# A chunked delta-rule scan on one core: chunk blocks in two homes, level products on four quarters, the inverse turned by identity products, the next pair opened ahead of the outputs

## The chip, the cores and the metric

One core of a Trainium2 chip. The metric is device microseconds of one execution of the whole program; a kernel's time is the median of several executions. Times from the profile are those of one profiled execution.

## The reference, cut to what matters

The program computes a block of an RWKV-7 time mix with a feed-forward part and then a second block with two more layers, for 512 tokens. The change lies in the delta-rule scan of the time mix: 12 heads of 64 columns, each with a 64 x 64 state that is updated token by token.

```python
def delta_rule_scan(r, w, k, v, a, b):
    def step(S, inp):
        r_t, w_t, k_t, v_t, a_t, b_t = inp
        sa = einsum('bhvk,bhk->bhv', S, a_t)
        S = S * w_t[:, :, None, :] + sa[..., None] * b_t[:, :, None, :] + v_t[..., None] * k_t[:, :, None, :]
        return S, einsum('bhvk,bhk->bhv', S, r_t)
...
y = delta_rule_scan(r_h, heads(decay), k_h, v_h, -kk, kk * a_h)
bonus = sum(r_h * k_h * r_k, axis=-1, keepdims=True) * v_h
```

## The kernel before, in words

**Tiling.** The 512 tokens (`T`) are cut into 8 chunks of 64 (`CH`, `NCH`), two to a token tile of 128 rows (`TT` = 4 tiles). The 12 heads go in 6 pairs (`PAIRS`); a pair fills 128 partitions, the even head `e` = 0 in partitions 0 to 63, the odd one in 64 to 127. In a chunk the recurrence becomes matrix products: with the decay folded into a, b, k and r (`ah`, `bh`, `kh`, `rh`), the 64 x 64 blocks a·b, a·k, r·b and r·k are masked, the matrix I - (a·b) is inverted, and from the inverse come `w_u`, the outputs `y` and `q`, and the chunk's step of the state, `g` and `h`. A second part (`Close`) then runs the state through the 8 chunks and finishes the time mix.

**The inverse.** It is built by doubling: `inv_T` starts from the 2 x 2 blocks, and each of 5 levels multiplies the part of a·b that belongs to it (`below`, cut by a mask on GpSimd) from both sides. Per level and head `make_x` gives x = below · inv_T (TensorE; ScalarE copies x out of PSUM), `make_m` gives inv · x (VectorE adds it to `inv_T`), and `make_t` gives its transpose, which VectorE adds to `inv`, so both the inverse and its transpose are kept. Every one of the three is 8 products of 64 x 64 with 64 columns; the two chunks of a token tile sit in the upper and the lower half of partitions and write to the same half, so a product uses one of two quarters of the array.

**Order.** Each engine has its own instruction stream, written out by hand; `Steps` names every step and gives one semaphore to an engine's list, and `wait(eng, name, round)` waits until that step is done. On TensorE the six pairs are written out one after the other (a Python loop), on ScalarE, VectorE and GpSimd they are a loop in hardware. `main(p, prep_next)` holds pair p's work and, between, the preparation of pair p + 1: `square`, `root`, `decays`, `still` on ScalarE; `decay_sum`, `new_key`, `clip`, `unit_key`, `against` (makes `ah`), `bonus` on VectorE; `middles`, `scaled_keys` (makes `b`, `bh`, `kh`), `reader` (makes `rh`) on GpSimd; and the two head sums, `key_norm` (kk_sum) and `bonus_sum` (rk_sum), 128 x 512 products on TensorE. For the first pair this preparation is spread over the last steps of the projection ahead of the scan (`front`, steps 18 to 24).

**One pair on TensorE, before.** `b` (bh by ah and rh, 128 columns, lines 1266 to 1269); the transposes of token tiles 0 and 1 (`turn`, 128 x 128, of ah, bh, kh and v); `ab`; `k` (kh by ah and rh); x of level 1 for both heads; the turns of tiles 2 and 3; then the levels in the order x0, t1 of the level before, x1, m0, t0, m1, with `av` and kk_sum after level 2 and rk_sum after level 5; then `wu0`, `wu1` and `out`, which has six groups of four products for each token tile, each on all four quarters. ScalarE copies `w_u` between wu and out. `b` of the next pair is issued after all of out.

A product helper records all of these on line 1218 (`mm`), transposes on 1228 and the head sums on 1047 and 1052. In the trace an fp32 product shows as two weight loads and two matmuls, a transpose as one of each.

Of the kernel before, what the change touches and what calls it, by code (L numbers as in the profile page):

```python
# [22 lines left out]
P = 128  # L23
# [312 lines left out]
LEVELS = range(1, 6)  # L336
MASK_LEVEL0_T, MASK_BEFORE_T, MASK_UPTO_T = 6, 7, 8
PREP_ACT = ["k_squared", "v_still", "kk_log", "kk_root", "e_pos", "e_neg", "e_prev", "pass"]
PREP_DVE = ["cum", "k_part", "k_new", "kk_clip", "kk", "rk", "ah", "bonus", "rh_kept"]
PREP_POOL = ["mid", "mid_prev", "ends", "passes", "b", "bh", "kh", "rh"]  # L340
PREP_PE = ["kk_sum", "rk_sum"]


def main_steps():
    both = range(2)
# [5 lines left out]
    act = ["tok0", "ab0", "ab1", "tok1", "x0_1", "x1_1", "tok2", "tok3", "x0_2", "x1_2", "a_side", "x0_3", "av", "x1_3", "x0_4", "x1_4",  # L351
           "x0_5", "x1_5", "wu0", "wu1", "h", "y"]
    dve = [f"{n}{e}" for n in ("inv_T", "inv_T_eye", "rb", "inv", "aks") for e in both] + ["m0_1", "t0_1", "m1_1"]
    for lv in range(2, 6):
        dve += [f"t1_{lv - 1}", f"m0_{lv}"] + ([f"t0_{lv}"] if lv < 5 else []) + [f"m1_{lv}"]
    dve += ["g", "q"]
    pool = ["below1_0", "below1_1", "inv_eye0", "inv_eye1"] + [f"below{lv}_{e}" for lv in range(2, 6) for e in both]
    return act, dve, pool, pe
# [75 lines left out]
def front(k, t, block, scan):  # L434
# [113 lines left out]
    def _(act):  # L548
# [39 lines left out]
        for s, (kind, b) in enumerate(groups):  # L588
# [68 lines left out]
            if s == 19:  # L657
                act.wait_ge(shifted, moved.index(groups.index(("rw", 2 * PAIRS))) + 1)
                scan.square(act, 0)
                scan.still(act, 0)  # L660
            if s == 20:
                scan.root(act, 0)
            if s == 21:
                scan.decays(act, 0)

    @block.vector
    def _(dve):
# [25 lines left out]
        for s, (kind, b) in enumerate(groups):  # L693
# [45 lines left out]
            if s == 19:  # L739
                scan.new_key(dve, 0)  # L740
            if s == 20:
                scan.clip(dve, 0)
            if s == 21:
                scan.unit_key(dve, 0)
            if s == 22:
                scan.against(dve, 0)
            if s == 24:
                scan.bonus(dve, 0)

    @block.tensor  # L750
    def _(pe):
# [45 lines left out]
        for s, (kind, b) in enumerate(groups):  # L797
# [83 lines left out]
            if s == 23:  # L881
                scan.bonus_sum(pe, 0)
# [3 lines left out]
Scan = namedtuple("Scan", "square still root decays clip decay_sum new_key unit_key against bonus middles scaled_keys reader key_norm bonus_sum begin_act begin_dve begin_pool begin_pe main act_s dve_p pe_s state temps")  # L886


def scan_chunks(k, t, passes, mix):
# [6 lines left out]
    rk_sum, kh = sq, kn  # L896
# [3 lines left out]
    def two(name, shape):  # L900
# [4 lines left out]
    tok = t.place("tok", [P, TT, 4, P])  # L905
    at_ab = t.next_place
    ab, inv, x = (two(s, [TT, CH]) for s in ("ab", "inv", "x"))
# [3 lines left out]
    a_av, w_u = t.place("a_av", [P, 2, TT, P]), two("w_u", [TT, P])  # L911
    bank_x, bank_m, bank_t = ((e, e + 3) for e in range(3))
# [4 lines left out]
        (PREP_ACT, PREP_DVE, PREP_POOL, PREP_PE)))  # L917

# [19 lines left out]
    def twos(bank):  # L938
        return ps[:, bank, :].rearrange("p (q w t) -> p q w t", q=TT, w=2)

    def by_parity(tile):
        return tile.rearrange("p (q c k) -> p c q k", c=2, k=HD)

    def out_halves(first, half):

        return ps[:, first:first + 2, half * TT * CH:(half + 1) * TT * CH].rearrange("p c (q k) -> p c q k", q=TT)

    OUT_Q, OUT_G, OUT_Y, OUT_H = (0, 0), (0, 1), (3, 0), (3, 1)
    mids = per_chunk(cum)[:, :, CH // 2 - 1:CH // 2]

    def square(act, p):
        pe_p.wait(act, "rk_sum", p, 1)
        act_p.did("k_squared", act.activation(sq, blk(slab, SLAB_K + p), ACT.Square, scale=col(cols["rw_k_k"], p)))

    def still(act, p):
        pe_s.wait(act, "turn3", p, 1)
        dve_p.wait(act, "bonus", p, 1)
        act_p.did("v_still", act.copy(v_st[:], blk(slab, SLAB_V + p)))
# [7 lines left out]
    def decays(act, p):  # L966
        pool_p.wait(act, "mid", p)
        dve_p.wait(act, "rh_kept", p, 1)
        act_p.did("e_pos", act.activation(e_pos, mid, ACT.Exp, scale=-LOG_DECAY))
        pool_p.wait(act, "mid_prev", p)  # L970
        act_p.wait(act, "e_pos", p)
        act_p.did("e_neg", act.activation(mid, mid, ACT.Exp, scale=LOG_DECAY))
        act_p.did("e_prev", act.activation(prev, prev, ACT.Exp, scale=-LOG_DECAY))
        pool_p.wait(act, "passes", p)
# [11 lines left out]
    def new_key(dve, p):  # L986
        pe_s.wait(dve, "turn3", p, 1)
# [6 lines left out]
    def unit_key(dve, p):  # L994
# [4 lines left out]
        pe_p.wait(dve, "kk_sum", p)  # L999
        dve_p.wait(dve, "k_new", p)  # L1000
        dve_p.did("rk", dve.scalar_tensor_tensor(rk_sum[:], blk(slab, SLAB_R + p), col(cols["rw_r_k"], p), kn, ALU.mult, ALU.mult))

    def against(dve, p):
        act_p.wait(dve, "e_prev", p)
        dve_p.wait(dve, "kk", p)
        pe_s.wait(dve, "turn3", p, 1)
        dve_p.did("ah", dve.scalar_tensor_tensor(ah, kk, -1.0, prev, ALU.mult, ALU.mult))

    def bonus(dve, p):
        pe_p.wait(dve, "rk_sum", p)  # L1010
        act_p.wait(dve, "v_still", p)
        dve_p.did("bonus", dve.tensor_tensor(blk(slab, SLAB_V + p), ps[:, 7, :], v_st[:], ALU.mult))
# [17 lines left out]
    def scaled_keys(pool, p):  # L1030
        dve_p.wait(pool, "kk", p)
        pe_s.wait(pool, "turn3", p, 1)
# [3 lines left out]
        pool_p.did("bh", pool.tensor_tensor(bh[:], bh[:], mid, ALU.mult))  # L1036
        dve_p.wait(pool, "rk", p)
        pool_p.did("kh", pool.tensor_tensor(kh[:], kn, mid, ALU.mult))

    def reader(pool, p):  # L1040
        act_p.wait(pool, "e_pos", p)
        pool_p.did("rh", pool.tensor_tensor(rh, blk(slab, SLAB_R + p), e_pos, ALU.mult))

    def key_norm(pe, p):
        act_p.wait(pe, "k_squared", p)
        dve_p.wait(pe, "bonus", p, 1)
        pe_p.did("kk_sum", pe.matmul(ps[:, 7, :], k.head_ones[:], sq, start=True, stop=True))

    def bonus_sum(pe, p):
        dve_p.wait(pe, "kk_clip", p)  # L1050
        dve_p.wait(pe, "rk", p)
        pe_p.did("rk_sum", pe.matmul(ps[:, 7, :], k.head_ones[:], rk_sum[:], start=True, stop=True))

    def begin_act(act):
        act_s.begin(act)
        act_p.begin(act)

    def begin_dve(dve):
        dve_s.begin(dve)
        dve_p.begin(dve)  # L1060

    def begin_pool(pool):
        pool_s.begin(pool)
        pool_p.begin(pool)

    def begin_pe(pe):
        pe_s.begin(pe)
        pe_p.begin(pe)

    def main(block, close):  # L1070

        @block.scalar
        def _(act):
            def main(p, prep_next):
                def keep_tok(q):
                    pe_s.wait(act, f"turn{q}", p)
                    act_s.did(f"tok{q}", act.copy(tok[:, q, :, :], ps[:, 6 + q % 2, :].rearrange("p (n t) -> p n t", n=4)))

                def keep_x(e, lv):
                    pe_s.wait(act, f"x{e}_{lv}", p)  # L1080
                    act_s.did(f"x{e}_{lv}", act.copy(x[e][:], low(bank_x[e])))
# [3 lines left out]
                keep_tok(0)  # L1085
                for e in range(2):
                    pe_s.wait(act, "ab", p)
                    pool_s.wait(act, f"below5_{e}", p, 1)
                    act_s.did(f"ab{e}", act.copy(ab[e][:], low(bank_x[e])))
                keep_tok(1)  # L1090
                keep_x(0, 1)
                keep_x(1, 1)
                keep_tok(2)
                keep_tok(3)
                keep_x(0, 2)
                keep_x(1, 2)
                act_s.wait(act, "tok3", p)
                act_s.did("a_side", act.copy(a_av[:, :, :, 0:HD], tok[:, :, 0, :].rearrange("p q (e c) -> p e q c", e=2)))
# [4 lines left out]
                keep_x(0, 3)  # L1103
                pe_s.wait(act, "av", p)
                act_s.did("av", act.copy(a_av[:, :, :, HD:P], ps[:, 6, :].rearrange("p (e q v) -> p e q v", e=2, q=TT)))
                keep_x(1, 3)
                keep_x(0, 4)
                if prep_next:
                    root(act, p + 1)
                keep_x(1, 4)  # L1110
                keep_x(0, 5)
                keep_x(1, 5)
                if prep_next:
                    decays(act, p + 1)
                for e in range(2):
                    pe_s.wait(act, f"wu{e}", p)
                    act_s.did(f"wu{e}", act.copy(w_u[e][:], ps[:, bank_t[e], :].rearrange("p (q c) -> p q c", q=TT)))
                pe_s.wait(act, "out", p)
                act_s.did("h", act.copy(by_parity(blk(rate, p)), out_halves(*OUT_H)))
                act_s.did("y", act.copy(by_parity(blk(slab, SLAB_K + p)), out_halves(*OUT_Y)))  # L1120

            with act.Fori(0, PAIRS - 1) as p:
# [5 lines left out]
        def _(dve):  # L1128
            def main(p, prep_next):
                def add_m(e, lv):  # L1130
                    pe_s.wait(dve, f"m{e}_{lv}", p)
                    dve_s.wait(dve, f"m{e}_{lv - 1}" if lv > 1 else f"inv_T_eye{e}", p)
                    dve_s.did(f"m{e}_{lv}", dve.tensor_tensor(inv_T[e][:], low(bank_m[e]), inv_T[e][:], ALU.add))

                def add_t(e, lv):
                    pe_s.wait(dve, f"t{e}_{lv}", p)
                    dve_s.did(f"t{e}_{lv}", dve.tensor_tensor(inv[e][:], low(bank_t[e]), inv[e][:], ALU.add))

                for e in range(2):
                    pe_s.wait(dve, "b", p)  # L1140
# [2220 lines left out]
```

## Time and profile before

| | |
|---|---|
| median of 3 runs | 1949.79 us (1948.95 to 1953.14) |
| span of the profiled execution | 1949.5 us, 32648 instructions |
| TensorE busy | 1872.8 us, 96%, 13677 matmuls and as many weight loads |
| VectorE, ScalarE, GpSimd busy | 923.3, 741.2, 235.6 us |
| granted TensorE clock, mean | 0.986 |
| DMA, mean | 76 GB/s |

The profiled execution's own time is its span, from the first to the last instruction of the program. The scan of the six pairs lies between 192.96 us (the first `b`) and 373.20 us (the last output product); the projection with the weight products is ahead of it, `Close` behind it. "Busy" is the time in which at least one instruction of the engine ran. Matmuls are pipelined, so the rate of a group is read from where the next group starts, not from the length that is shown. The word in brackets at a row's end is the idle time ahead of it and what ended it; "issue" means that the trace shows nothing for which the engine waited.

### The profile page before, as it was taken

How to read it: one execution, taken by the hardware profiler on the slowest of the kernel's cores; microseconds unless marked ns; L12 is line 12 of the kernel's file. 1: busy time of each engine (PE TensorE's matmuls, PEld its weight loads, DVE VectorE, ACT ScalarE, POOL GpSimd, SP SyncE). 2: the span in 40 equal slices, each digit the busy share in tenths (PEclk: the TensorE clock that was granted, in tenths of full speed). 3: DMA queues.
4: the chain of work that ended last, by engine and by line, in shares of the span. 5: the costliest groups of instructions: out<-in, count | busy, mean ns of one | idle time of the engine just before them, and what ended most of it. 6: DMA issues, size and time to landing. Idle time of an engine off the chain costs nothing. (4 is left out here: it accounts for less than half of the span.)

```text
span 1949.5 us, 32648 instructions
## 1 busy us (share of the span) xinstructions
PE 1872.8 (96%) x13677; PEld 1529.4 (78%) x13677; DVE 923.3 (47%) x1380; ACT 741.2 (38%) x1208; POOL 235.6 (12%) x295
## 2 busy tenths in 40 slices
PE   7999989889999999999999899999999999999998
PEld 6777877757888888778866688888888888888888
DVE  4446766555433444466368564343322763433223
ACT  6633444343321232245358453322222552222222
POOL 4012656410000000000124100000130000000000
PEclk9999999999999999999989999999999999999999
DMA  5222000012322322362100213223233113232222
GB/s 183 87 80 72 4 3 3 12 44 89 106 87 90 105 87 87 99 125 87 44 1 2 66 66 108 87 91 104 75 112 95 52 63 102 87 107 77 87 92 71
DMA packets 152069, 147.97 MB, mean 76 GB/s; under 512 B 13533, under 2 KB 149883, under 8 KB 151931
## 3 DMA queue, kind: packets, MB, share of 16 engines
q1 hardware_dynamic: 151804, 145.91, 23.8%
q8 instruction: 109, 1.79, 0.4%
q14 instruction: 30, 0.24, 0.0%
q10 hardware_dynamic: 126, 0.04, 0.0%
HBM read 143.84 MB, written 2.10 MB: 75 GB/s over the span
## 5 line engine op out<-in xcount | busy, mean ns | idle before, releaser
L243 DVE TENSOR_TENSOR weight_low<-weight_ring,weight_high 128x2048 fp32r<-128x2048 f32 (+2 forms) x141 | 301.1, 2135 | 482.6 <-ACT weight_high L234 482.5
L234 ACT CAST weight_high<-weight_ring 128x2048 fp32r<-128x2048 f32 (+2 forms) x141 | 249.9, 1773 | 320.6 <-PE psum L263 320.0
L261 PE MATMUL psum<-tail_operand_high,weight_high 128*128 128x512 f32 (+1 forms) x768 | 292.9, 381 | 8.6 <-DVE tail_operand_low L2815 7.9
L263 PE MATMUL psum<-tail_operand_high,weight_low 128*128 128x512 f32 (+1 forms) x768 | 290.7, 378 | 0.0
L262 PE MATMUL psum<-tail_operand_low,weight_high 128*128 128x512 f32 (+1 forms) x768 | 290.7, 378 | 0.0
L261 PE MATMUL psum<-tail_hidden_high,weight_high 128*128 128x512 f32 (+1 forms) x520 | 183.2, 352 | 2.5 <-DVE tail_hidden_low L3290 2.5
L263 PE MATMUL psum<-tail_hidden_high,weight_low 128*128 128x512 f32 (+1 forms) x520 | 182.7, 351 | 0.0
L262 PE MATMUL psum<-tail_hidden_low,weight_high 128*128 128x512 f32 (+1 forms) x520 | 182.6, 351 | 0.0
L261 PEld LDWEIGHTS psum<-tail_operand_high,weight_high 128*128 128x128 f32 x768 | 145.7, 190 | 39.9 <-issue 5.9
L262 PEld LDWEIGHTS psum<-tail_operand_low,weight_high 128*128 128x128 f32 x768 | 145.8, 190 | 29.8 <-issue 0.5
L263 PEld LDWEIGHTS psum<-tail_operand_high,weight_low 128*128 128x128 f32 x768 | 145.8, 190 | 29.4
L261 PE MATMUL psum<-middle_operand_high,weight_high 128*128 128x512 f32 (+1 forms) x392 | 156.2, 398 | 0.8 <-DVE middle_part L1782 0.8
L263 PE MATMUL psum<-middle_operand_high,weight_low 128*128 128x512 f32 (+1 forms) x392 | 155.3, 396 | 0.0
L262 PE MATMUL psum<-middle_operand_low,weight_high 128*128 128x512 f32 (+1 forms) x392 | 155.3, 396 | 0.0
L261 PE MATMUL psum<-middle_hidden_high,weight_high 128*128 128x512 f32 x320 | 128.0, 400 | 5.2 <-DVE middle_hidden_low L1658 5.2
L263 PE MATMUL psum<-middle_hidden_high,weight_low 128*128 128x512 f32 x320 | 127.8, 399 | 0.0
L262 PE MATMUL psum<-middle_hidden_low,weight_high 128*128 128x512 f32 x320 | 127.8, 399 | 0.0
L261 PEld LDWEIGHTS psum<-tail_hidden_high,weight_high 128*128 128x128 f32 x520 | 98.4, 189 | 17.4 <-issue 2.7
L262 PEld LDWEIGHTS psum<-tail_hidden_low,weight_high 128*128 128x128 f32 x520 | 98.3, 189 | 14.6
L263 PEld LDWEIGHTS psum<-tail_hidden_high,weight_low 128*128 128x128 f32 x520 | 98.3, 189 | 14.4
L2916 ACT CAST tail_hidden_high<-tail_gate 128x512 fp32r<-128x512 f32 x44 | 27.3, 621 | 162.1 <-DVE tail_gate L2944 162.1
L261 PEld LDWEIGHTS psum<-middle_operand_high,weight_high 128*128 128x128 f32 (+1 forms) x392 | 73.4, 187 | 19.7 <-DVE middle_part L1782 1.2
(441 smaller groups left out, 3140.0 us busy)
## 6 DMA issues: line engine op xcount, KB each, us to landing
weight_ring<-in_w_ff SPq DMA_DIRECT2D x32, 1024.0 KB, 5.2
weight_ring<-in_ffn_w_gate SPq DMA_DIRECT2D x22, 1024.0 KB, 5.1
weight_ring<-in_ffn_w_up SPq DMA_DIRECT2D x22, 1024.0 KB, 5.1
weight_ring<-in_ffn_w_down SPq DMA_DIRECT2D x16, 768.0 KB, 4.4
weight_ring<-in_rw_in SPq DMA_DIRECT2D x11, 1024.0 KB, 5.1
weight_ring<-in_ffn_w_down SPq DMA_DIRECT2D x16, 640.0 KB, 3.9
weight_ring<-in_attn_w_in SPq DMA_DIRECT2D x9, 1024.0 KB, 5.4
weight_ring<-in_w_out SPq DMA_DIRECT2D x4, 1024.0 KB, 5.0
```

What stands on the lines that cost most here:

```text
L234: act.copy(self.w_hi[:, slot, 0:n], self.ring[:, slot, 0:n]).then_inc(self.panel_high, 1)
L243: dve.tensor_tensor(self.w_lo[:, slot, 0:n], self.ring[:, slot, 0:n], self.w_hi[:, slot, 0:n], ALU.subtract).then_inc(self.panel_low, 1)
L261: pe.matmul(out, w_hi, x_hi, start=start, stop=False)
L262: pe.matmul(out, w_hi, x_lo, start=False, stop=False)
L263: return pe.matmul(out, w_lo, x_hi, start=False, stop=stop)
L2916: act.copy(t.hidden_hi[:, i - 1 + m, :], gate[:, at, :]).then_inc(high, 1)
```

## The change

**Two homes.** A chunk's 64 x 64 blocks are no longer all kept in the half of partitions where its tokens sit. Some (`ab`, `inv_T`, `below`, `a_av`) stay by token tile and chunk parity, the others (`rb`, `aks`, the turned copies `tok_b`, `tok_k`, `tok_v`, `w_u`) are kept by half of the sequence; the products lead from one home to the other, so that upper and lower rows and columns all occur.

**Level products.** `make_x` gives x in the other home, and in the same group the transpose of `inv_T` by products with a 64 x 64 identity; ScalarE copies both in one copy of 512 columns (`x_inv`). `make_m` multiplies the two. `make_t`, the kept `inv`, its masks and its adds are gone.

**Turns.** The 16 transposes become four groups of 16 products with the identity (`turn_v`, `turn_b`, `turn_k`, `turn_a`), spread over the levels.

**Opening.** `b` is split: bh by ah (`b`) and ah by bh (`ab`) of pair p + 1 are issued between wu and the outputs of pair p (`opening`), and so are the first masks on VectorE, the two copies of `ab` on ScalarE and the first level's cuts on GpSimd; bh by rh (`rb`) is issued at the head of the pair. The outputs are in two parts: `read` (what `g` and `q` need) and `out`.

**Preparation.** It is dealt out anew: on VectorE `bonus` and `against` stand ahead of the last add of head 0, `bonus_key` (rk) between the last adds of the two heads, and `keep_reader` after `q`; ScalarE's four decays are spread over levels 3 to 5; rk_sum belongs to its own pair's main part and is not in `front`. In the last pair ScalarE splits the next weight panel at the head of the pair instead of in the middle.

```diff
 def main_steps():
-    pe = ["b", "turn0", "turn1", "ab", "k", "x0_1", "x1_1", "turn2", "turn3", "m0_1", "t0_1", "m1_1"]
-    for lv in range(2, 6):
-        pe += [f"x0_{lv}", f"t1_{lv - 1}", f"x1_{lv}", f"m0_{lv}"] + ([f"t0_{lv}"] if lv < 5 else []) + [f"m1_{lv}"]
-        pe += ["av"] if lv == 2 else []
-    pe += ["wu0", "wu1", "out"]
+    pe = ["rb", "x0_1", "x1_1", "m0_1", "turn_v", "x0_2", "m1_1", "x1_2", "m0_2", "k", "x0_3", "m1_2", "turn_b", "x1_3", "m0_3",
+          "turn_k", "x0_4", "m1_3", "av", "x1_4", "m0_4", "turn_a", "x0_5", "m1_4", "rk_sum", "x1_5", "m0_5", "m1_5",
+          "wu0", "wu1", "read", "out"]
...
+            def opening(p):
+                dve_p.wait(pe, "ah", p)
+                pool_p.wait(pe, "bh", p)
+                act_s.wait(pe, "av", p, 1)
+                for q in range(TT):
+                    for e, c in quads:
+                        last = mm(ps[halves[c], BANK_E[e], at(q)], bh[halves[e], chunk(q, c)], ah[halves[e], chunk(q, c)])
+                pe_o.did("b", last)
+                act_s.wait(pe, "wu0", p, 1)
...
                 def make_x(e, lv):
...
-                    for q in range(TT):
-                        for cs in halves:
-                            last = mm(ps[cs, bank_x[e], q * CH:(q + 1) * CH], below[e][cs, lv - 1, q, :], inv_T[e][cs, q, :])
+                    for r in range(2):
+                        for c, g in quads:
+                            q = 2 * g + r
+                            mm(ps[halves[g], BANK_X[e] + c, at(r)], below[e][halves[c], lv - 1, q, :], inv_T[e][halves[c], q, :])
+                    for r in range(2):
+                        for c, g in quads:
+                            last = mm(ps[halves[g], BANK_X[e] + c, at(2 + r)], inv_T[e][halves[c], 2 * g + r, :], k.eye64[halves[c], :])
                     pe_s.did(f"x{e}_{lv}", last)
 
                 def make_m(e, lv):
                     act_s.wait(pe, f"x{e}_{lv}", p)
...
+                    for r in range(2):
+                        for g, c in quads:
+                            s = 2 * r + c
+                            last = mm(ps[halves[c], BANK_X[e] + g, at(r, first=TT * CH)], x_inv[e][halves[g], 1, s, :], x_inv[e][halves[g], 0, s, :])
                     pe_s.did(f"m{e}_{lv}", last)
 
-                def make_t(e, lv):
...
+                def turn(name, src):
+                    for s in range(TT):
+                        for e, g in quads:
+                            last = mm(ps[halves[g], BANK_E2[e], at(s)], src[halves[e], chunk(2 * g + s // 2, s % 2)], k.eye64[halves[e], :])
+                    pe_s.did(f"turn_{name}", last)
...
@@ VectorE, main @@
+                add_m(1, 4)
+                pe_s.wait(dve, "rk_sum", p)
+                act_p.wait(dve, "v_still", p)
+                dve_s.did("bonus", dve.tensor_tensor(blk(slab, SLAB_V + p), ps[:, 7, :], v_st[:], ALU.mult))
                 if prep_next:
                     against(dve, p + 1)
+                add_m(0, 5)
+                if prep_next:
+                    bonus_key(dve, p + 1)
+                add_m(1, 5)
+                if prep_next:
+                    opening(p + 1)
+                pe_s.wait(dve, "read", p)
```

## Rows read from the trace of the kernel before

**Rows 1.** Stretches: us; busy PE, PEld, DVE, ACT, POOL (instructions); clock; DMA share; GB/s.

```profile
192.96:373.20 180.24, 161.09 (x4917) 142.69 (x4916) 119.61 (x226) 81.21 (x173) 114.57 (x120) 1.00 0.02 6
376.00:395.00 19.00, 14.88 (x322) 11.52 (x323) 9.97 (x18) 2.53 (x5) 0.00 (x0) 1.00 0.01 3
409.00:415.00 6.00, 5.09 (x12) 4.06 (x13) 4.91 (x8) 3.68 (x8) 0.00 (x0) 0.50 0.01 3
```

**Rows 2.** TensorE in order of time, one pair: start us, us, instruction, count.

```profile
234.74 1.10 PE L1218 MATMUL psum<-scan_tok,scan_aks 64*64 64x64 f32 x32
235.77 1.12 PE L1047 MATMUL psum<-mixer_mixed,head_ones 128*128 128x512 f32 x2
...
237.34 0.63 PE L1218 MATMUL psum<-scan_inv,scan_x 64*64 64x64 f32 x16
237.81 0.63 PE L1218 MATMUL psum<-scan_inv_T,scan_below 64*64 64x64 f32 x16
...
247.50 1.96 PE L1218 MATMUL psum<-scan_a_av,scan_inv_T 64*64 64x128 f32 x32
```

**Rows 3.** TensorE in order of time: four-quarter groups, a stop, a hole after the scan.

```profile
192.96 1.10 PE L1218 MATMUL psum<-front_ar,front_bh 64*64 64x128 f32 x32
...
250.24 0.46 PE L1218 MATMUL psum<-scan_rb,scan_w_u 64*64 64x64 f32 x16 [0.78 <-ACT scan_w_u L1117]
...
250.96 0.44 PE L1218 MATMUL psum<-scan_rb,scan_w_u 64*64 64x64 f32 x16
...
287.99 1.08 PE L1218 MATMUL psum<-front_ar,mixer_mixed 64*64 64x128 f32 x26 [0.17 <-issue]
...
409.91 0.76 PE L261 MATMUL psum<-middle_hidden_high,weight_high 128*128 128x512 f32 x1 [5.15 <-DVE middle_hidden_low L1658]
```

**Rows 4.** DMA queues in the scan, 192.96 to 373.20: packets, MB, share of 16.

```profile
q8 instruction: 39, 0.64, 1.4%
```

**Rows 5.** The line of the waits, in the scan: count, ns, first and last.

```profile
L330 PEldq EVENT_SEMAPHORE  x173: 51/51/1549, 193.2 to 372.9; - x173
```

**Rows 6.** Who waited for whom, 190 to 345: us, times, longest.

```profile
PE psum L1218 <- issue: 3.5, 5, 1.1
```

**Rows 7.** Stretches of some 128 matmuls each; columns as in rows 1.

```profile
312.51:315.39 2.88, 2.35 (x144) 2.10 (x137) 0.99 (x3) 0.81 (x2) 0.00 (x0) 1.00 0.02 6
284.15:287.99 3.84, 3.67 (x128) 3.09 (x127) 2.73 (x7) 2.41 (x5) 0.00 (x0) 1.00 0.02 4
345.25:348.82 3.57, 3.57 (x128) 3.12 (x127) 2.37 (x6) 1.66 (x3) 0.00 (x0) 1.00 0.02 5
358.02:362.19 4.17, 4.05 (x128) 3.88 (x127) 2.16 (x5) 2.70 (x5) 4.02 (x4) 1.00 0.02 4
348.82:354.19 5.37, 5.00 (x126) 4.41 (x127) 4.39 (x9) 2.96 (x7) 4.86 (x7) 1.00 0.09 18
```

**Rows 8.** DMA from 284.15 to 288, in 40 slices, and its instruction queue.

```profile
GB/s 0 0 0 0 0 0 0 0 0 0 0 170 0 0 0 0 0 0 0 0 0 0 0 0 0 0 0 0 0 0 0 0 0 0 0 0 0 0 0 0
...
q8 instruction: 1, 0.02, 2.0%
```

**Rows 9.** VectorE's groups in the scan: count, busy us, mean ns, idle before.

```profile
L1137 DVE TENSOR_TENSOR scan_inv<-psum,scan_inv 128x256 f32<-128x256 f32 x48 | 20.3, 422 | 6.2 <-PE psum L1218 5.7
L1149 DVE TENSOR_TENSOR scan_inv<-scan_ab,first_block_chunk_masks 128x256 f32<-128x256 f32 x12 | 8.7, 766 | 0.1
...
L1007 DVE SCALAR_TENSOR_TENSOR front_ar<-mixer_mixed,rwkv_slab 128x512 f32<-128x512 f32 x5 | 6.3, 1254 | 0.3
...
L1001 DVE SCALAR_TENSOR_TENSOR mixer_mixed<-rwkv_slab,columns_a,mixer_mixed 128x512 f32<-128x512 f32 x5 | 3.7, 745 | 0.0
...
L1012 DVE TENSOR_TENSOR rwkv_slab<-psum,mixer_mixed 128x512 f32 x5 | 3.4, 678 | 0.0
```

**Rows 10.** ScalarE's groups in the scan: columns as in rows 9.

```profile
L1081 ACT COPY scan_x<-psum 128x256 f32<-128x256 f32 x60 | 22.3, 371 | 55.6 <-PE psum L1218 55.2
L1077 ACT COPY scan_tok<-psum 128x512 f32<-128x512 f32 x24 | 13.6, 592 | 3.2 <-PE psum L1228 3.2
```

More of the change, by code:

```diff
@@ L663, in _ @@
             if s == 21:
-                scan.decays(act, 0)
+                for part in scan.decays:
+                    part(act, 0)
+                scan.still(act, 0)
     @block.vector
@@ L1083, in main @@
                 if prep_next:
                     square(act, p + 1)
[L1085 to L1090, printed above, removed]
+                else:
+                    close.split_panel(act)
                 keep_x(0, 1)
                 keep_x(1, 1)
-                keep_tok(2)
@@ L1265, in main @@
-                act_s.wait(pe, "wu1", p, 1)
-                for q in range(TT):
-                    for e, rows, c, cs in quads:
-                        last = mm(ps[cs, bank_t[e], q * P:(q + 1) * P], bh[rows, chunk(q, c)], ar[rows, :, chunk(q, c)])
-                pe_s.did("b", last)
-                if p == 0:
-                    t.banks_free(pe, 1)
-                act_p.wait(pe, "v_still", p)
-                dve_p.wait(pe, "bonus", p)
-                act_s.wait(pe, "av", p, 1)
-                turn(0)
@@ new lines, in main @@
+                dve_s.wait(pe, "rb1", p)
+                for s in range(TT):
+                    for e, g in quads:
+                        n = chunk(2 * g + s // 2, s % 2)
+                        last = mm(ps[halves[g], BANK_E[e], at(s, P)], kh[halves[e], n], ar[halves[e], :, n])
+                pe_s.did("k", last)
+                make_x(0, 3)
+                make_m(1, 2)
+                if prep_next:
+                    dve_p.wait(pe, "kk_clip", p + 1)
+                turn("b", bh)
@@ new lines, in main @@
+                make_x(1, 3)
+                make_m(0, 3)
+                act_s.wait(pe, "tok_b", p)
+                turn("k", kh)
+                make_x(0, 4)
+                make_m(1, 3)
+                dve_s.wait(pe, "aks1", p)
+                for r in range(2):
+                    for e in range(2):
+                        for g, c in quads:
+                            s = 2 * r + c
+                            last = mm(ps[halves[c], BANK_E[g], at(2 * r + e)], aks[e][halves[g], s, 0, :], tok_v[halves[g], s, halves[e]])
@@ new lines, in main @@
+                pe_s.did("rk_sum", pe.matmul(ps[:, 7, :], k.head_ones[:], rk, start=True, stop=True))
+                make_x(1, 5)
+                make_m(0, 5)
+                make_m(1, 5)
+                act_s.wait(pe, "av", p)
+                dve_s.wait(pe, "bonus", p)
+                make_wu(0, BANK_E2)
+                make_wu(1, (0, 1))
+                if prep_next:
+                    opening(p + 1)
+                w, u = slice(0, HD), slice(HD, P)
+                where = [(s, e, g) for s in range(TT) for e, g in quads]
@@ L1383, in tables @@
         pool.tensor_tensor(self.centre_of, self.k.ident[:], self.mean_of, ALU.subtract).then_inc(self.meant, 1)
+        self.scan.dve_s.wait(pool, "bonus", PAIRS - 1)
         for p in range(PAIRS):
@@ L1424, in pe @@
         pe.wait_ge(self.landed, 16)
-        self.scan.act_s.wait(pe, "av", PAIRS - 1)
+        self.scan.act_s.wait(pe, "wu0", PAIRS - 1)
         for i in range(2):
```

439 lines of the change are left out of this document (220 added, 219 removed).

## The prediction

> **What bounds the kernel now.** I read the stretches first, then TensorE's order of time in one pair of heads, then the queue that brings instructions, then the other engines. The scan of the six pairs takes 180.24 us of the 1949.5 us span, 30.0 us a pair, and TensorE is busy in 161.09 of them while VectorE, ScalarE and GpSimd are busy 119.61, 81.21 and 114.57 us [rows 1]: the reader is to see that only TensorE is near full. Nothing later runs beside the scan, so what it loses the kernel loses.
>
> Why is TensorE full? A level product on two quarters of the array (16 matmul instructions, which are 8 fp32 products) follows the one before after 0.47 us, 58 ns a product [rows 2]. The output products, on all four quarters, go from one token tile to the next in 0.72 us with 24 products, 30 ns each [rows 3]. So four quarters work twice as fast as two, and before is slow per product. That is the engine's side.
>
> The other side is the supply of instructions. In the scan one queue brings 39 packets with 0.64 MB, 16.4 KB each [rows 4]. TensorE ran 4917 matmuls, 4916 weight loads [rows 1] and 173 waits [rows 5] there, 10,006 in all, 256 to a packet. I call 256 instructions a line. TensorE stops with no releaser but "issue" five times, 3.5 us in all [rows 6], and every such stop stands on a line's border: the stretches of [rows 7] run from border to border and hold some 128 matmuls each. A line seems to be asked for when TensorE enters the line before it: from 284.15, where it enters one, the next packet moves at slice 11 of 40 (1.1 us later), for 2.0% of 16 queues times 3.85 us, 1.2 us, and lands near 286.5; the first instruction of the new line runs at 287.99 after a stop of 0.17 [rows 3, 8]. So a line that TensorE eats too fast costs ask, move and arrival, 1.1 + 1.2 + 1.5 = 3.8 us. Five lines in which it was held at the end, and began without a head start, lasted 3.57 to 4.17 us, 3.85 in the mean (three of them stand); the shortest with a head start lasted 2.88 [rows 7]. Over all 39 a packet moves for 1.4% x 16 x 180.24 / 39 = 1.04 us [rows 4], less than the 1.2 in the held ones, so I put a held line at 3.7 us, between 3.5 and 3.85. The present scan takes 180.24 / 39.1 = 4.6 us a line: the supply binds it only in places, but its level loop (two quarters, 32 instructions in 0.47 us, 256 in 3.7) already goes at just that rate.
>
> The Trainium skill's page "Advanced Engine Details and Errata", section "ISA Cache", gives a line of 16 KB or 256 instructions and "Only 2 cache lines!", and also 128 KB for TensorE. The trace agrees on the line (16.4 KB [rows 4]) and on one line ahead; eight lines ahead, as 128 KB would hold, it doesn't show, since TensorE stops at a border while one packet is on its way. With eight lines the sum would be that of the first rival.
>
> **The change part by part.** *Instructions.* Each fp32 product is two loads and two matmuls; a transpose by the identity is one of each. Before, a pair has 402 products (b, ab, k 48, levels 224, av and wu 32, outputs 96, two head sums) and 16 transposes: 402 x 4 + 32 = 1640. After, b, ab, rb, k 64; x 160 (half of them turn the inverse by the identity), m 80; turns 64 instead of 16 transposes; av, wu 32; outputs 96; sums 2: 498 x 4 = 1992. With some 18 waits a pair (I count them in the new order; two go into one instruction) 2010, for six pairs 12,055, 47.1 lines.
>
> *TensorE's own time.* x 160 x 30 ns = 4.8, m 2.4, turns 1.9, b + ab + rb 1.6, k 1.05 (row of 128 columns, 1.10 less overlap [rows 3]), av 0.5 (1.03 on two quarters [rows 2]), wu 1.05 (from 1.96), outputs 2.9, sums 2.1 [rows 2]: 18.3 us a pair, where before it was 161.09 / 6 = 26.8. That gain of 8.5 us a pair is real on the engine. But 18.3 us is 2.3 us a line, and a line arrives each 3.7. So: 47.1 x 3.7 = **174.3 us** (164.9 at 3.5, 181.3 at 3.85).
>
> *Other engines.* The change drops 48 adds of the second inverse and its masks on VectorE (20.3 + 8.7 us [rows 9]); the copy of x grows from 256 to 512 columns, from 371 ns to about the 592 of the token copy [rows 10], + 13.3 us on ScalarE. VectorE then needs (119.61 - 29) / 6 = 15 us a pair, ScalarE (81.21 + 13.3) / 6 = 16, GpSimd no more than its present 19 [rows 1]: all under 29 us. The round of one level (x 0.48, copy 0.59, m 0.24, add 0.42, about 0.3 after each matmul group) is 2.3 us for two half-levels of some 165 instructions, which the supply brings in 4.7. Level waits therefore hide under it at nothing; without it they would cost about 0.3 us a half-level, 3 us a pair.
>
> *The end of the levels.* VectorE now does `bonus`, then `ah` of the next pair, then the last add of head 0, then `rk`, then that of head 1. `bonus` waits for rk_sum. Behind it: 0.68 + 1.25 + 0.42 + 0.75 + 0.42 [rows 9] and some 0.3 of handing over, 3.8 us until wu1 may start; wu and the opening of the next pair stand queued on TensorE behind that add. In the same time TensorE has x1_5, m0_5, m1_5 and wu0, 160 instructions, 2.3 us of supply. If rk_sum (1.12 us), that chain and wu1 (0.53) lie in one line, it lasts 5.9 us with the 60 instructions that are left, 2.2 more than 3.7; if a border falls inside, a part is absorbed by the next line, down to nothing. I take 1.5 us, nearer to the full price, for five pairs: **7.5** (0 to 11). The sixth opens nothing.
>
> *Opening early.* b, ab, their masks and the first level's cuts go beside the outputs, which last 384 instructions or 1.5 lines; the former wait of 0.78 ahead of the outputs [rows 3] lies inside the lines that I count, gone or not. First opening and first cuts: 0.5. In the last pair ScalarE splits the panel at the head instead of the middle: x0_1's copy is late by up to 1 us, and the hole at the former place closes: 0.5 (-0.5 to 1).
>
> *Front.* One head sum leaves it, and TensorE is full there: -1.1 (row of 1.12 [rows 2]; 0 if another engine were late).
>
> Sum: 174.3 + 7.5 + 1.0 = 182.8 against 180.2, +2.6; with the front +1.5. The profiled span of 1949.5 lies 0.3 under the median 1949.79 of the runs, so the time is **1951 us**. Own range, 3.5 with a tail of 0.5 to 3.85 with 2.2: 1937 to 1962.
>
> **The rivals.** *The engine decides, not the supply (1901 us).* If lines come in time, a pair takes 18.3 us plus 3 us of level waits and the tail's rest, near 22; six pairs save 6 x 8 = 48. The Trainium skill's "TensorEngine Tiling (Array Packing)", section "Theoretical Speedup", points there: up to 2x for a dimension of 64. The trace agrees on the rate (30 against 58 ns) but only in bursts that end in a stop at a border. For: five stops in 39 lines are few. Against: each dense burst longer than a line has one.
>
> *Slower: the tail lies at the head of a line (1967 us).* If TensorE stands waiting just after it enters a line, the next packet is asked for late; from 348.82 it waited so, and that line lasted 5.37 us [rows 7]. Then each of five pairs pays 2.2 + 1.1, and held lines 3.85: 181.3 + 16.5 + 1 - 1.1 against 180.2. It decides if the wait for `m0_5` begins within the first dozens of a line's instructions. For: the wait is long and comes each pair. Against: borders move by 218 instructions a pair, so it can hit some pairs only.
>
> *Slower clock (1998 us).* TensorE will be busy 61% with a hole in each line. At 1.2 GHz 18.3 us become 36.6 and the pair 38. For: after a hole of 5.15 us [rows 3] the granted clock was 0.50, the level of 1.2 GHz. Against: with 14.88 of 19 us busy it stayed at 1.00, 2.4 GHz [rows 1].
>
> *The four quarters don't run side by side here.* Then x, m and turns cost 58 ns, TensorE 26.7 us a pair, still under 29 of supply: 1951 to 1955, so its chance lies in the forecast's. The time would not tell; the spacing of the groups would.
>
> **How the numbers follow.** A difference under 0.2% (3.9 us) can't be told from none. Forecast 0.60: of it 0.13 faster, 0.25 no change, 0.22 slower. Engine decides 0.16, faster. Tail at the head 0.17 and clock 0.05, slower. Other 0.02, split. Faster 0.30, same 0.26, slower 0.44. The range takes the own range, the tail's case, and a part of the way to the engine's: 1932 to 1968.
>
> **What would show it.** Right: some 47 packets of instructions in the scan; "issue" as TensorE's largest releaser; border-to-border stretches of 3.5 to 3.9 us with matmul groups inside them at half their former spacing; TensorE busy near 110 us of 180; a wait for the last adds ahead of wu. Wrong: packets closer than 3 us for many lines on end, or two in flight; then the scan would be near 130 us. If holes are there but end on VectorE's adds rather than issue, the tail was mis-sized, not the supply.

## The result, and the profile after

The changed kernel takes 1953.25 us (median; 1948.95 to 1956.46), the kernel before 1949.1 on the same chip: ratio 1.0019, 95% interval 1.0011 to 1.0028. The forecast was 1951, no change; what came is slower by 0.2%, at the edge of what the prediction calls no difference. The stretch of the scan in the profiled execution, from the first product of the opening to the first product behind it, and the stretch from there to the next layer (columns as in [rows 1]):

```profile
189.20:376.89 187.69, 133.07 (x5975) 112.45 (x5974) 97.46 (x169) 90.11 (x167) 95.16 (x107) 0.96 0.02 6
376.89:413.54 36.65, 26.66 (x350) 16.29 (x349) 19.63 (x33) 14.76 (x25) 10.61 (x8) 0.97 0.01 2
```

Against [rows 1] the reader is to see three things. TensorE's busy time fell by 28 us, VectorE's by 22, GpSimd's by 19 (ScalarE's rose by 9): the change did make the work smaller. TensorE's instructions rose from 10,006 to 5975 + 5974 + 108 waits = 12,057. And the stretch is 7.45 us longer; since it begins 3.76 us earlier, its end, and with it the next layer, is 3.6 us later. That is the loss in the scan. The spans of the two profiled executions, 1949.5 and 1950.7 us, lie only 1.2 apart, because what stands behind the scan, the same work in both kernels, took 2.4 us less in the second. In all the profiles here it takes 1571 to 1578 us, so a few microseconds are better read from the scan than from the program's time.

The waits counted, the queue that brings instructions, and what TensorE waited for in the scan (us, times, longest; [rows 4 to 6] before):

```profile
L330 PEldq EVENT_SEMAPHORE  x108: 51/51/51, 192.7 to 376.4; - x108
```

```profile
q8 instruction: 47, 0.77, 1.7%
```

```profile
PE psum L1247 <- issue: 38.3, 35, 1.9
PE psum L1247 <- DVE scan_inv_T L1161: 8.3, 28, 1.3
```

"Issue", TensorE idle with nothing that the profile shows to wait for, grew to 38.3 us; before it was 3.5 in the 155 us of [rows 6] and 4.7 in the whole scan. Where it lies is seen in TensorE's order of time over one line of instructions:

```profile
250.49 0.27 PE L1247 MATMUL psum<-scan_tok_b,scan_w_u 64*64 64x64 f32 x1 [1.36 <-issue]
...
252.17 0.33 PE L1247 MATMUL psum<-scan_tok_v,scan_tok_k 64*64 64x64 f32 x8
252.29 0.29 PE L1247 MATMUL psum<-scan_w_u,scan_tok_b 64*64 64x64 f32 x7
253.94 0.27 PE L1247 MATMUL psum<-scan_w_u,scan_tok_b 64*64 64x64 f32 x1 [1.36 <-issue]
```

Groups of eight matmuls follow each other in 0.12 us, as on four quarters before [rows 3]; 128 of them are through in 1.9 us; then the engine stands still until 253.94, in the middle of a group: there the next 256 instructions begin. The line lasted 3.45 us, and for 1.36 of it TensorE stood still.

### The profile page after: what moved, and what is told of

It reads as the page before. It is cut to its first block and busy times, and to the rows that moved or that the text cites. A ratio compares the mean times of both kernels' runs of the same rounds, so it can differ in the third digit from the quotient of the medians.

```text
span 1950.7 us, 34554 instructions
## 1 busy us (share of the span) xinstructions
PE 1837.5 (94%) x14733; PEld 1492.5 (77%) x14733; DVE 899.5 (46%) x1320; ACT 750.1 (38%) x1202; POOL 219.5 (11%) x283
```

## The experiments

Theory S: TensorE gets its instructions in lines of 256 that cost 3.5 to 3.9 us each, and the changed scan is its number of lines. Rivals: TensorE's own time or the waits of the levels hold it; the tail on VectorE does. Each run was timed beside the kernel before, whose medians were 1948.97 to 1950.31; "+" and "-" are against the median of the changed kernel, which was not run again beside them. The intervals are some 2 us to either side, so differences under 3 us say little.

**More instructions, little work** (e1_extra)

```
                 last = mm(... src[halves[e], chunk(2 * g + s // 2, s % 2)], k.eye64[halves[e], :])
+        for _ in range(0 if name == "v" else 8):
+            for e, g in quads:
+                last = mm(ps[halves[g], BANK_E2[e], 4 * CH:4 * CH + 1], k.eye64[halves[e], :], k.eye64[halves[e], 0:1])
```

> Based on the changed kernel; 64 more products a pair of heads, each one column wide, behind the products of the turns b and k, into a PSUM column that nothing reads: 256 more instructions a pair, next to no array time. Supply theory (a line of 256 instructions each 3.7 us): one line more a pair, six in all, 22 us slower, 18 to 25; six more packets of instructions in the scan. Rival (TensorE's own time or the latency of the levels decides): 64 x 15 ns or less of array time a pair, at most 6 us slower.

1982.79 us, ratio 1.0166 (1.0150 to 1.0182), +29.5; the scan 213.39 us, 25.7 more, with 53 packets instead of 47. As theory S has it, with 4.3 us a line. But the rival was priced too low: the 29 such products of this row (58 matmuls, two to a product) took 1.03 us, so 64 are some 2 us of array time a pair, not under 1, and the granted clock of the scan fell from 0.96 to 0.86. TensorE's busy time rose by 27 us, as much as the scan. Alone this run does not decide.

```profile
239.67 1.03 PE L1247 MATMUL psum<-first_block_eye 64*64 64x1 f32 x58 [1.81 <-issue]
```

**More work, no instructions** (e2_wide)

```
-   mm(ps[halves[g], BANK_E2[e], at(s)], src[halves[e], chunk(...)], k.eye64[halves[e], :])
+   mm(wider(ps[halves[g], BANK_E2[e]], s), src[halves[e], chunk(...)], twice(e))    # two identities, 128 columns
... (the same for the turn of a and the identity half of x)
```

> Based on the changed kernel; the four turns and the identity half of x multiply by two identities side by side, 128 columns instead of 64, the second 64 columns written where the next product overwrites them or nothing reads: as many instructions as before, but 144 products a pair take twice their array time, some 29 ns more each, 4.2 us a pair, 25 us in six. Supply theory: the added time fills holes at the borders of lines; 0 to 6 us slower, and the idle time of TensorE that ends on issue falls by about as much as its busy time grows. Rival (TensorE's own time decides): 20 to 25 us slower.

1951.91 us, ratio 1.0016 (1.0006 to 1.0025), -1.3: nothing. The stretch of the scan and its largest wait:

```profile
189.31:375.78 186.47, 148.02 (x5976) 126.96 (x5975) 97.30 (x169) 90.91 (x167) 94.55 (x107) 0.99 0.02 6
```

```profile
PE psum L1247 <- issue: 26.4, 30, 1.9
```

TensorE is busy 15 us more, its weight loads 15 us more (126.96 after 112.45), idle on issue 12 us less, and the scan no longer, at a granted clock of 0.99 after 0.96. So neither its own time nor its weight loads hold the changed scan.

**Fewer instructions by wider products** (e3_turns, e4_x, e5_both)

```
-   for e, g in quads:                                         # a turn: 16 products
-       last = mm(ps[halves[g], BANK_E2[e], at(s)], src[halves[e], chunk(...)], k.eye64[halves[e], :])
+   last = mm(ps[:, BANK_E2[0], at(s, P)], src[:, at(s, P)], k.ident[:])             # 4 products
...
-   for c, g in quads:                                         # identity half of x: 8 products
-       last = mm(ps[halves[g], BANK_X[e] + c, at(2 + r)], inv_T[e][halves[c], 2 * g + r, :], k.eye64[halves[c], :])
+   last = mm(ps[:, BANK_X[e] + r, P:2 * P], inv_T[e][:, 2 * r:2 * r + 2, :]..., k.ident[:])   # 2 products
```

> Based on the changed kernel; each turn of a 128 x 512 operand by four 128 x 128 products with the identity instead of sixteen of 64 x 64 (for that v, b and k keep the chunks that go to the same place of the two homes side by side, which costs VectorE two instructions for one at k and the bonus key): 48 products less a pair, 192 instructions, 0.75 lines, while the array time of a turn grows from 0.47 to some 0.86 us. Supply theory: 4.5 lines less in all, 17 us faster, 13 to 20. Rival (TensorE's own time or the levels' latency decides): 4 turns x 0.39 us more a pair, up to 9 us slower, or no change.

> Based on the changed kernel; the identity half of each x by two 128 x 128 products instead of eight of 64 x 64 (the inverse's tiles are kept in another order for that): 60 products less for each pair's ten x, 240 instructions, 0.94 lines; the array time of that half grows from 0.24 to some 0.43 us, on the path of each level. Supply theory: 5.6 lines less in all, 21 us faster, 16 to 24. Rival (the engine's time or the latency of the levels decides): 10 x 0.19 us a pair, up to 12 us slower.

> Based on the changed kernel; the turns and the identity half of x both by 128 x 128 products, as in the two kernels before that did one of them: 432 instructions a pair less, 10.1 lines in all. Each alone took four to six lines away and gave some 2 us of the scan. Theory A (the supply is not alone: right under it lies the chain of the levels on TensorE, x of one head, m of the other, add, x of the other, which took 2.2 us a half-level with the longer x): again next to nothing, 0 to 6 us faster than the changed kernel. Theory B (the supply alone decides, and the two single kernels lost their gain to borders that fell badly): 25 to 38 us faster.

1953.13, 1952.68 and 1966.76 us; ratios 1.0018 (1.0005 to 1.0030), 1.0014 (1.0004 to 1.0024) and 1.0093 (1.0078 to 1.0108). With 42, 41 and 37 packets, none gained against the changed kernel, and both together lost 13.5 us. What theory S expected failed on all three, and theory A on the last. TensorE's order of time in e4 shows what I had mis-sized:

```profile
265.57 0.46 PE L1253 MATMUL psum<-scan_inv_T,scan_below 64*64 64x64 f32 x16 [0.26 <-POOL scan_below L1226]
265.96 0.71 PE L1253 MATMUL psum<-identity,scan_inv_T 128*128 128x128 f32 x4
266.60 0.46 PE L1253 MATMUL psum<-scan_x_inv 64*64 64x64 f32 x16
266.88 0.65 PE L1253 MATMUL psum<-first_block_eye,mixer_mixed 64*64 64x64 f32 x32
267.79 0.46 PE L1253 MATMUL psum<-scan_inv_T,scan_below 64*64 64x64 f32 x16 [0.26 <-DVE scan_inv_T L1167]
```

An x takes 265.57 to 266.60, 1.03 us, where the changed kernel took 0.49 (275.21 to 275.70 in the fence on the tail below). I had reckoned 0.19 more; with the changes from 64 x 64 to 128 x 128 and back it is 0.54, on the path of each of ten half-levels: 5.4 us a pair against 0.94 lines, 3.5 us, saved. How much of it is the change of size, and how much the product itself, was not separated. These kernels take supply away and put TensorE time in its place (145, 159 and 172 us busy, after 133), so they neither bear theory S out nor refute it. That e5 is slower with ten lines less shows that a second limit stands close under the supply. I read it as m, add, x of the other head (266.60 to 267.79, 1.19 us) and the x between, but the prices don't close: by them e4 should have lost 11 us, and it lost nothing.

**The order of the levels** (e9_order, e10_both_order)

```
-   x(0, lv)  m(1, lv - 1)  turn  x(1, lv)  m(0, lv)          # in words; PE's order
+   x(0, lv)  x(1, lv)  turn or sum  m(0, lv)  m(1, lv)
...
-   against; add_m(0, 5); bonus_key; add_m(1, 5)               # VectorE's tail
+   add_m(0, 5); add_m(1, 5); against; bonus; bonus_key
...
-   make_wu(0, BANK_E2)    make_wu(1, (0, 1))
+   make_wu(0, (0, 1))     make_wu(1, (2, 3))
```

> Based on the changed kernel, the products as they are; the order within a level is x of head 0, x of head 1, m of head 0, m of head 1, with turns and sums between x and m, instead of x0, m1, x1, m0; VectorE's preparation of the next pair stands behind the add of head 1; w and u go to the banks of x, so that they don't wait for the bonus, whose sum stands behind the last m; kh of the next pair is made behind its first cuts. As many instructions. Theory A (supply and chain are about equally long): -6 to +4 us, since the supply still holds it. Theory C (the chain of the levels decides, the stops on issue are filled-in waiting): 15 us faster or more.

> Based on the changed kernel; both sets of 128 x 128 products and the new order of the levels together: 1578 instructions a pair, 6.2 lines, and a level of some 2.5 us for both heads where the old order takes 4.4. Theory A: only both together give a gain, 6.2 lines x 3.7 = 23 us a pair, or TensorE's own 22 us; scan 135 to 155 us, 30 to 50 us faster than the changed kernel. Theory B or C: about what the better of the two parts gives alone.

1948.93 us, ratio 0.9997 (0.9988 to 1.0006), -4.3, the scan 183.00 us with 47 packets: theory A's "-6 to +4". Waits for the adds fell from 8.3 to 3.9 us, the stops on issue were still 32.9 (38.3 in the changed kernel):

```profile
190.59:373.59 183.00, 134.90 (x5976) 113.22 (x5975) 98.84 (x169) 87.11 (x167) 91.54 (x105) 0.95 0.03 6
```

```profile
PE psum L1250 <- issue: 32.9, 29, 2.0
```

With the wide products 1948.68 us, 1.0001 (0.9992 to 1.0010), scan 181.36 with 37 packets: theory A expected 30 to 50 us and failed. What came is what theories B and C had been given, no more than the better part alone; but B had failed in e5 and C in e9, so none of the three fits all of these runs. One level there, 258.81 to 263.13:

```profile
258.81 0.46 PE L1266 MATMUL psum<-scan_inv_T,scan_below 64*64 64x64 f32 x16 [0.50 <-DVE scan_inv_T L1180]
259.21 0.71 PE L1266 MATMUL psum<-identity,scan_inv_T 128*128 128x128 f32 x4
...
260.79 1.02 PE L1071 MATMUL psum<-mixer_mixed,head_ones 128*128 128x512 f32 x2
261.74 0.46 PE L1266 MATMUL psum<-scan_x_inv 64*64 64x64 f32 x16
262.02 1.06 PE L1266 MATMUL psum<-front_ar,mixer_mixed 64*64 64x128 f32 x32
```

After its first wait each group begins when the one before is done: here TensorE's own work, longer by the wide products as in e4, fills the level.

**Fewer instructions, no added work** (e11_stream, e13_shared), the runs that decide, both on e9's order. In e11 the identity half of x is changed in the same way as the turns, and nothing is transposed, so it computes other values. e13 computes everything; with its turns of a and b made one with other products, these turns and their copies on ScalarE also move from the levels to the opening and the head of the pair, which e11 does not do.

```
-   for s in range(TT):                                                       # e11: a turn, 16 products -> 4
-       for e, g in quads: mm(ps[halves[g], BANK_E2[e], at(s)], src[halves[e], chunk(...)], k.eye64[halves[e], :])
+   for e, g in quads: mm(ps[halves[g], BANK_E2[e], IN_X], k.eye64[halves[e], :], src[halves[e], at(g, 2 * P)])
...
-   mm(ps[halves[g], BANK_E[e], at(s)], bh[halves[e], n], rh[halves[e], n])   # e13: rb and turn of b in one
+   mm(beside(ps[halves[g], BANK_E[e]], s), bh[halves[e], n], with_eye(halves[e], T + HD + n.start))
-   mm(ps[halves[e], g, at(s)], w_u[e][halves[g], s, w], rb[e][halves[g], s, :])
-   mm(ps[halves[e], g, at(TT + s)], w_u[e][halves[g], s, w], tok_b[halves[g], s, halves[e]])
+   mm(beside(ps[halves[e], g], s), w_u[e][halves[g], s, w], tok_rb[halves[g], 0:3:2, e, s, :])
```

> Based on the kernel with the new order of the levels (x0, x1, m0, m1), whose scan took 182.8 us with 47.1 lines. Here the identity is the fixed operand in the turns and in the identity half of x, and the data stream through it in products of 256 and 128 columns: as many columns, 88 products a pair less, 352 instructions, 8.25 lines in all. It leaves out the transposition of these operands, so what follows is computed from other numbers. It takes instructions away without the longer 128 x 128 products. Supply theory: 38.8 lines of 3.7 to 4.2 us, scan 144 to 163 us, 20 to 39 us faster than with the order alone. Rival (the scan is held by the work and the waits around the products, whatever their instructions): scan over 176 us, at most 6 faster.

> Based on the same order; the whole computation, with products that have the same fixed operand made one: bh with rh and the identity side by side (rb and the turn of b), ah with bh and the identity (ab and the turn of a), w with rb and the token form of b (G and Q); for that bh, identity, rh and ah lie in one tile, the token form of b, the inverse and rb in another. 48 products a pair less, 192 instructions, 4.5 lines in all, with the same columns and fewer weight loads, so no array time is added. Supply theory: 17 us faster than the order alone, 12 to 18, near 1932. Rival: no change, 1944 to 1951.

1924.49 us, ratio 0.9870 (0.9853 to 0.9886), 24.4 under e9; and 1935.39 us, ratio 0.9927 (0.9913 to 0.9941), 13.5 under e9. Both inside what theory S expected. The scans of e11 and e13, each with its packets and its stops (e9's stand above):

```profile
189.24:348.96 159.72, 129.70 (x4920) 100.87 (x4919) 98.33 (x169) 86.73 (x167) 92.00 (x105) 0.97 0.02 7
```

```profile
q8 instruction: 39, 0.64, 1.7%
```

```profile
PE psum L1250 <- issue: 14.6, 17, 1.7
```

```profile
192.05:360.08 168.03, 130.37 (x5400) 109.36 (x5399) 99.95 (x169) 87.94 (x167) 90.72 (x105) 0.97 0.03 7
```

```profile
q8 instruction: 43, 0.70, 1.8%
```

```profile
PE psum L1252 <- issue: 22.5, 23, 1.4
```

TensorE's busy time lies 5 us under e9's 134.90 (e2 had 15 us more of it for nothing), the other engines' are much the same. The scan fell from 183.00 by 23.3 and 15.0 us, of which stops on issue are 18.3 and 10.4. For 8.25 and 4.5 lines less that is 2.8 and 3.3 us a line; why not 3.7 isn't shown. e13 is faster than both kernels.

**The tail, and the opening** (e6_tail, e7_late)

```
-   against(dve, p + 1); add_m(0, 5); bonus_key(dve, p + 1); add_m(1, 5)      # e6, on VectorE
+   add_m(0, 5); add_m(1, 5); against(dve, p + 1); bonus_key(dve, p + 1)
...
-   opening(p + 1)                                                            # e7, on TensorE: ahead of the outputs
    ... outputs ...
+   opening(p + 1)                                                            # behind them; ScalarE, VectorE likewise
```

> Based on the changed kernel; on VectorE the next pair's ah and rk stand behind the last adds of both heads instead of between them, so that wu waits for bonus and the two adds alone. Tail as the prediction has it (1.5 us a pair for the work between the adds): 4 to 7 us faster. Rival (the wait is hidden under the next line of instructions, or moves on to the next pair's opening, which waits for ah): no change, -2 to +2.

> Based on the changed kernel with its own order of levels; the next pair's opening (b, ab, their masks and copies) stands behind this pair's outputs on TensorE, ScalarE and VectorE again. As many instructions. If opening early is worth something: the masks of b (four operations, some 2 us) and the first cuts are late at x of level 1, where only ab and rb, 0.9 us, cover them; 1.3 us a pair, 4 to 8 us slower. If the supply hides it: within 2 us.

e6: 1954.17 us, ratio 1.0026 (1.0015 to 1.0036), +0.9: the rival. VectorE there:

```profile
307.44 0.68 DVE L1191 TENSOR_TENSOR rwkv_slab<-psum,mixer_mixed 128x512 f32 x1
308.93 0.42 DVE L1161 TENSOR_TENSOR scan_inv_T<-psum,scan_inv_T 128x256 f32<-128x256 f32 x1 [0.82 <-PE psum L1246]
309.86 0.43 DVE L1161 TENSOR_TENSOR scan_inv_T<-psum,scan_inv_T 128x256 f32<-128x256 f32 x1 [0.51 <-PE psum L1246]
```

With the work between the adds gone, VectorE waits for TensorE in its place: that work had been free. e7: 1958.23 us, ratio 1.0037 (1.0025 to 1.0050), +5.0 by the medians, inside "4 to 8 slower", though only 3.5 by the ratios; its scan took 193.58, 5.9 more. After the late opening x of level 1 waits for VectorE's masks. So opening ahead of the output is worth some 3 to 6 us.

```profile
261.10 0.30 PE L1246 MATMUL psum<-scan_inv_T,scan_below 64*64 64x64 f32 x5 [0.84 <-DVE scan_rb L1165]
```

**The same dose in the kernel before** (e14_before_extra)

```
+   for _ in range(8):                                    # ahead of each turn of four transposes
+       for cs in halves:
+           mm(ps[cs, 6 + q % 2, 0:1], k.eye64[cs, :], k.eye64[cs, 0:1])
    for n, src in enumerate((ah, bh, kh, v_st)):
```

> Based on the kernel before the change: 64 more products of one column a pair, 16 ahead of each of the four turns, 256 instructions a pair, the same dose that made the changed kernel 29 us slower. If the kernel before is held by its products and waits and the supply only touches it (39.1 lines in 180.2 us, 4.6 us a line): 45.1 lines x 3.7 = 167 us of supply still fit under 180; part of the dose shows where a line already ends in a stop, 3 to 12 us slower. Rival (the supply holds it as it holds the changed kernel, each line at its full price): 22 to 29 us slower.

1989.08 us, ratio 1.0196 (1.0178 to 1.0214), 40 us more: both numbers missed. The stops on issue hardly grew (5.2 us after 4.7), so the supply is not what it paid; TensorE's busy time grew by 40.8 us from 161.09 [rows 1], as much as the scan. The scan, two groups of 16 of the added products, what follows them, and the clock of that stretch:

```profile
192.76:413.37 220.61, 201.88 (x5686) 181.94 (x5685) 117.43 (x226) 82.08 (x173) 110.95 (x120) 0.91 0.02 5
```

```profile
236.35 1.05 PE L1218 MATMUL psum<-first_block_eye 64*64 64x1 f32 x32
...
238.27 1.87 PE L1218 MATMUL psum<-first_block_eye 64*64 64x1 f32 x32
...
241.12 1.12 PE L1218 MATMUL psum<-scan_x,scan_inv 64*64 64x64 f32 x16
242.03 1.06 PE L1218 MATMUL psum<-scan_inv,scan_x 64*64 64x64 f32 x16
```

```profile
236.00:246.00 10.00, 10.00 (x206) 9.31 (x206) 3.25 (x6) 2.41 (x7) 9.67 (x14) 0.66 0.01 3
```

On two quarters such a product costs some 60 ns with one column, as one of 64 does [rows 2]: in this pair three groups of 1.0 us and one of 1.8 are 4.8 us; then four level groups follow each other in 0.84 instead of 0.47 us at a clock partly at its lower level, 1.5 more. That is 6.3 of the 7.0 us that a pair grew (30.5 to 37.5, from one wu to the next). So the kernel before was held by TensorE's time. It is this that the change took away, and the supply, which a line of before (180.24 / 39 = 4.6 us) still covered, came up in its place.

## Why the prediction was right

*Instructions and lines: right.* 12,055 and 47.1 lines were predicted; 12,057 and 47 packets came.

*The line: a term mis-sized by 0.1 us.* From 187.69 take 2.4 for the first opening and 5.8 for the tails (both below): 179.4 us for 47.1 lines, 3.81 each where I took 3.7, inside 3.5 to 3.85. That is 5.1 us more. Half-clock is in it: from 299 to 305 the granted clock was 0.50, the level of 1.2 GHz, and the line begun at 297.64 lasted 4.64 us.

```profile
299.00:301.00 2.00, 2.00 (x81) 1.99 (x79) 0.59 (x2) 1.72 (x4) 0.00 (x0) 0.50 0.04 8
```

*TensorE's own time: mis-sized, but right that it doesn't matter.* I had 110 us busy and it was 133; part of that is the half-clock, the rest was not taken apart. e2 added to it for nothing. The first rival (1901 us) failed there; its rate was right, an x of 16 products in 0.49 us.

*The tail: right size, wrong cause.* The lines at the ends of the five pairs, those that begin at 210.16, 241.83, 273.58, 302.28 and 334.57, lasted 4.45 to 5.22 us, 5.8 us in all above the median line of 3.80 (the longest has half-clock in it); I had 7.5. But e6 shows that ah and rk between the adds are not the reason. VectorE's order of time in one tail:

```profile
304.18 0.92 DVE L993 SCALAR_TENSOR_TENSOR mixer_mixed<-rwkv_lw_rate,rwkv_slab 128x512 f32 x1
305.24 1.53 DVE L995 SCALAR_TENSOR_TENSOR mixer_mixed<-mixer_mixed,columns_a,rwkv_slab 128x512 f32<-128x512 f32 x1
306.70 0.41 DVE L1161 TENSOR_TENSOR scan_inv_T<-psum,scan_inv_T 128x256 f32<-128x256 f32 x1
307.16 0.69 DVE L1191 TENSOR_TENSOR rwkv_slab<-psum,mixer_mixed 128x512 f32 x1
307.76 0.68 DVE L1012 SCALAR_TENSOR_TENSOR front_ar<-mixer_mixed,rwkv_slab 128x512 f32<-128x512 f32 x1
```

The last x waits for the add at 306.70, and that stands behind the two operations of the new key, 2.5 us, which my chain of the tail did not hold. But TensorE stood still for it only 0.37 us here, 0.19 in the line from 273.58 and 1.29 in the one from 334.57, so it isn't shown that the new key makes up the tail. `ah` itself took 0.68 us, not the 1.25 of [rows 9].

In some of these lines the tail costs the supply as my second rival described, in a milder form. (The line of 5.37 us that I had given as its sign is none: TensorE was busy for 5.00 of it [rows 7].) In the line that begins at 273.58 TensorE first runs a sum and then waits:

```profile
273.58 0.39 PE L1247 MATMUL psum<-scan_x_inv 64*64 64x64 f32 x10 [1.14 <-issue]
273.90 1.13 PE L1372 MATMUL psum<-first_block_k_mem_T,head_ones 128*128 128x512 f32 x2
275.21 0.46 PE L1247 MATMUL psum<-scan_inv_T,scan_below 64*64 64x64 f32 x16 [0.19 <-DVE scan_inv_T L1161]
275.46 0.44 PE L1247 MATMUL psum<-first_block_eye,scan_inv_T 64*64 64x64 f32 x16
275.70 0.44 PE L1247 MATMUL psum<-scan_x_inv 64*64 64x64 f32 x16
```

The DMA's busy share in 40 slices, first of 250.48 to 253.95, then of this line, 273.58 to 278.78:

```profile
DMA  0000000000006000000000000000000000000000
```

```profile
DMA  0000000000000000000000400000000000000000
```

The next packet moves at slice 12 of 0.087 us, 1.0 us after the border, in the first, and at slice 22 of 0.13 us, 2.9 us after it, in the second, and that line lasted 5.19 us. Counted over all the scan's lines, eight had their packet 1.9 to 2.9 us after the border; they lasted 4.45 to 5.19 us, 8.0 us in all above the median line, and only two of them are among the five tails. All eight began slowly, with 22 to 85 instructions in the first microsecond (138 in the line of 250.48), behind a head sum, the product `k` or a wait; but four lines that began as slowly (214.60, 302.28, 307.50, 339.46) had their packet at 1.05 to 1.27 us, so a slow start goes with a late packet without deciding it alone. The Trainium skill's page "Advanced Engine Details and Errata", section "ISA Cache", says "Only 2 cache lines!"; the trace agrees that no more than the next line is on its way.

*Front: right in sum, not in place.* The scan began 3.76 us earlier, not 1.1; but rb of the first pair waits for the opening's masks, which stand behind VectorE's work for the front:

```profile
189.71 0.65 PE L1247 MATMUL psum<-front_bh,front_ar 64*64 64x64 f32 x32
192.80 1.01 PE L1247 MATMUL psum<-front_ar,front_bh 64*64 64x64 f32 x32 [2.44 <-DVE scan_inv_T L1149]
```

2.44 of the 3.76 go there, 1.3 remain. I had 0.5 for the first opening. The 3.76 is itself uncertain: in the runs that keep the changed opening, from e1 to e11, the scan began between 189.20 and 191.51.

*Sum.* Line +5.1, tails -1.7, first opening +1.9, and -0.5 for the last pair's term, which was not seen: the scan is 187.7, not 182.8. It begins 2.7 us earlier than I had it, so 2.2 remain, the distance of 1951 from 1953.25. That the early beginning took back half of the error was luck, and so is the exact fit, since the layers behind the scan alone differ by 2.4 us between the two profiles. The clock rival did not come: 0.96 over the scan.

## What to carry to other kernels

When products are packed on four quarters, count instructions as well as columns: here 256 instructions took 3.8 us in the changed scan, 1.9 of them array time where the loop was dense, and each line taken away gave back 2.8 to 3.3. Then the gain is in products with the same fixed operand made one (13.5 us here), not in fewer columns. Before taking instructions away by a wider product, measure what it costs on the path among products of another size.

## What had not been expected

Two 128 x 128 products in place of eight of 64 x 64 made an x dearer by 0.54 us, nearly three times the 0.19 reckoned. One-column products are no cheap dose: 60 ns each on two quarters, and the granted clock stood at 0.66 over 10 us with two groups of them (0.86 over the scan of e1). What decides when the next line is asked for, beside a slow start of the line, stays open: no run varied the place of a wait within a line.
